# A mixture-of-experts decoder block: the token listing as an fp32r product with the gate in two columns, and the bias product over 128 partitions

### Which function is being tuned?

```python
logits = (x @ w_router) + b_router
top_v, top_e = lax.top_k(logits, 4)
gates = jax.nn.softmax(top_v, axis=-1)
...
# for each expert e, on the tokens routed to it
h = x[toks] @ w_up[e] + b_up[e]          # (tokens, 1024) @ (1024, 2048)
gt, lin = jnp.split(h, 2, axis=-1)
gt = jnp.minimum(gt, 7.0); lin = jnp.clip(lin, -7.0, 7.0)
act = gt * jax.nn.sigmoid(1.702 * gt) * (lin + 1.0)
y = act @ w_down[e] + b_down[e]          # (tokens, 1024) @ (1024, 1024)
y = y * row_gate[:, None]                # summed into the tokens' rows
```

### What was edited?

The listing's operands (`onehot`, `info`) become fp32r. The gate no longer goes into one column but into two, the rounded gate and what the rounding left, and VectorE adds the two columns after the product. The offset SKIP of the indices goes from 4096 to 2048. The bias operands (`bup`, `sel`) grow from 64 to 128 partitions; the added rows are zeroed by GpSimd before the experts begin and the selector is zero there. The order in which the gate table is written changes a little, with a signal of its own.

```diff
--- before.py
+++ after.py
@@ -28,7 +28,7 @@
 LIMIT, ALPHA, EPS = 7.0, 1.702, 1e-6
 NEG = -1e30
 TAKEN = -3e38
-SKIP = 4096.0
+SKIP = 2048.0
 BLK = 128
 NB = SEQ // BLK
 RAW, SPLIT = 8, 3
@@ -88,7 +88,7 @@
         w_hi = sb("w_hi", [P, SPLIT, 2048], F32R)
         w_lo = sb("w_lo", [P, SPLIT, 2048], F32R)
         pos = sb("pos", [P, NT, NB * NE])
-        info = sb("info", [P, NT, NE, 3])
+        info = sb("info", [P, NT, NE, 4], F32R)
         st = sb("st", [P, 2, 16])
         flag = sb("flag", [P, 1], I32)
         brt = sb("brt", [P, NE])
@@ -160,15 +160,15 @@
             s_sb = sb("s_sb", [P, D], F32, s2)
             a_hi = sb("a_hi", [P, NK, P], F32R, s2)
             sb("under_r_hi", [P, 128], F32, s2)
-            onehot = sb("onehot", [P, NT, BLK], F32, s2)
+            onehot = sb("onehot", [P, NT, BLK], F32R, s2)
             xg = sb("xg", [P, D], F32, s2)
             x_hi = sb("x_hi", [P, 2, NK, P], F32R, s2)
             x_lo = sb("x_lo", [P, 2, NK, P], F32R, s2)
             sb("under_rl", [P, 512], F32, s2)
-            bup = sb("bup", [64, 2048], F32R, s2)
+            bup = sb("bup", [P, 2048], F32R, s2)
             y_sb = sb("y_sb", [P, D], F32, s2)
             a_lo = sb("a_lo", [P, NK, P], F32R, s2)
-            sel = sb("sel", [64, P], F32R, s2)
+            sel = sb("sel", [P, P], F32R, s2)
             pos_e = sb("pos_e", [P, NT], F32, s2)
             gidx = sb("gidx", [P, 1], I32, s2)
             didx = sb("didx", [P, 2, 1], I32, s2)
@@ -228,6 +228,7 @@
         gtp_done, gthi_done, gtlo_done = sem("gtp_done"), sem("gthi_done"), sem("gtlo_done")
         bdhi_done, bdlo_done, bd_done, bias_done = (sem(n) for n in ("bdhi_done", "bdlo_done", "bd_done", "bias_done"))
         xg_clear, tri_done = sem("xg_clear"), sem("tri_done")
+        info_done, bz_done = sem("info_done"), sem("bz_done")
         tab_done, flag_done = sem("tab_done"), sem("flag_done")
         buphi_done, bup_done = sem("buphi_done"), sem("bup_done")
 
@@ -422,6 +423,9 @@
                     if m >= 2 * len(POOL_J):
                         wait(ptap_done, m - 2 * len(POOL_J) + 1)
                     nc.gpsimd.tensor_tensor(acc[:, j, :], acc[:, j, :], prod[m % 2], ALU.add).then_inc(ptap_done, 1)
+            wait(ptap_done, (TAPS - 1) * len(POOL_J))
+            wait(pv_done, 4 * HEADS)
+            nc.gpsimd.memset(bup[64:P, :].bitcast(F32), 0.0).then_inc(bz_done, 1)
 
             def run(b):
                 s0 = b * NE
@@ -431,6 +435,7 @@
 
                     if isinstance(e, int) and e == 0 and isinstance(b, int):
                         wait(rlog_done, 1)
+                        wait(bz_done, 1)
                         nc.gpsimd.memset(xg[:, :], 0.0).then_inc(xg_clear, 1)
                         wait(tab_done, 1)
                         pool.sem_inc(pos_e_in)
@@ -458,7 +463,7 @@
 
                         c = base if isinstance(e, int) and e == 0 else up_chunk(base, e - 1, UPC, isinstance(e, int) and e == 1)
                         wait(used, c)
-                    nc.gpsimd.tensor_copy(sel[:, :], cst[0:64, bass.ds(EYE + e, 1)].broadcast_to([64, P])).then_inc(sel_in, 1)
+                    nc.gpsimd.tensor_copy(sel[:, :], cst[:, bass.ds(EYE + e, 1)].broadcast_to([P, P])).then_inc(sel_in, 1)
 
                 def scatter(e, par):
 
@@ -633,7 +638,7 @@
 
             nc.scalar.activation(tri_r[:, :], cst[:, TRI:TRI + 2 * P], ACT.Copy).then_inc(tri_done, 1)
             act.wait_ge(s_bup, 32)
-            nc.scalar.activation(bup[:, :], bup_raw, ACT.Copy).then_inc(buphi_done, 1)
+            nc.scalar.activation(bup[0:64, :], bup_raw, ACT.Copy).then_inc(buphi_done, 1)
             act.wait_ge(s_bdn, 32)
             nc.scalar.activation(bdn_hi[:, :], bdn_raw, ACT.Copy).then_inc(bdhi_done, 1)
             act.wait_ge(s_wr, 32)
@@ -1096,12 +1101,13 @@
             link(V.tensor_tensor(ex, ex, chosen, ALU.mult))
             link(V.reduce_sum(tot, ex, AX.X))
             link(V.reciprocal(tot, tot))
-            V.tensor_tensor(info[:, :, :, 2], ex, bc(tot.unsqueeze(2)), ALU.mult)
-            V.tensor_scalar(gt, cum, float(SEQ), -float(SEQ) - SKIP, ALU.mult, ALU.add)
-            V.tensor_scalar(info[:, :, :, 0], bc(cst[:, TOK:TOK + NT].unsqueeze(2)), -SKIP, None, ALU.add)
             V.tensor_tensor(twin[:, :, 0, :], ex, bc(tot.unsqueeze(2)), ALU.mult)
             link(V.tensor_tensor(twin[:, :, 1, :], ex, bc(tot.unsqueeze(2)), ALU.mult))
-            V.tensor_tensor(info[:, :, :, 1], gt, bc(cst[:, TOK:TOK + NT].unsqueeze(2)), ALU.add).then_inc(gates_done, 1)
+            V.tensor_scalar(gt, cum, float(SEQ), -float(SEQ) - SKIP, ALU.mult, ALU.add).then_inc(gates_done, 1)
+            link(V.tensor_copy(info[:, :, :, 2], twin[:, :, 0, :]))
+            V.tensor_scalar(info[:, :, :, 0], bc(cst[:, TOK:TOK + NT].unsqueeze(2)), -SKIP, None, ALU.add)
+            V.tensor_tensor(info[:, :, :, 1], gt, bc(cst[:, TOK:TOK + NT].unsqueeze(2)), ALU.add)
+            V.tensor_tensor(info[:, :, :, 3], twin[:, :, 0, :], info[:, :, :, 2].bitcast(F32), ALU.subtract).then_inc(info_done, 1)
 
             dve.wait_ge(pos_done, 1)
             V.tensor_scalar(work[:, 64:96], ps[:, 1, 128:160], 1.0, None, ALU.mult)
@@ -1139,7 +1145,7 @@
                         dve.wait_ge(xg_in, 16 * (s0 + e))
                     V.tensor_scalar(gidx[:, :], ps[:, 6, 0:1], SKIP, None, ALU.add)
                     V.tensor_scalar(didx[:, par, :], ps[:, 6, 1:2], SKIP, None, ALU.add)
-                    V.tensor_copy(gate[:, par, :], ps[:, 6, 2:3]).then_inc(idx_done, 1)
+                    V.reduce_sum(gate[:, par, :], ps[:, 6, 2:4], AX.X).then_inc(idx_done, 1)
 
                 def x_lo_copy(e, par):
                     for q in range(2):
@@ -1543,7 +1549,7 @@
 
                     pe.wait_ge(oh_done, s0 + e + 1)
                     for t in range(NT):
-                        i = mm(ps[:, 6, 0:3], onehot[:, t, :], info[:, t, bass.ds(e, 1), :].rearrange("p o c -> p (o c)"),
+                        i = mm(ps[:, 6, 0:4], onehot[:, t, :], info[:, t, bass.ds(e, 1), :].rearrange("p o c -> p (o c)"),
                                start=(t == 0), stop=(t == NT - 1))
                     i.then_inc(list_done, 1)
 
@@ -1613,6 +1619,8 @@
 
                 if isinstance(b, int):
                     pe.wait_ge(bup_done, 1)
+                    pe.wait_ge(bz_done, 1)
+                    pe.wait_ge(info_done, 1)
                 else:
                     pe.wait_ge(atlo_done, 2 * s0)
                 listing(0)
```

### What did one profiled run look like?

The page is one execution under the profiler, slowest core; times in us unless marked ns, Lnnn a source line. Parts: engine busy times, 40 slices in busy tenths (PEclk is TensorE's granted clock), DMA queues, the critical chain, the costliest instruction groups (busy, mean ns, idle before and its releaser), DMA issues.

```text
span 1735.9 us, 20814 instructions
## 1 busy us (share of the span) xinstructions
PE 1572.3 (91%) x6960; PEld 1255.5 (72%) x6960; DVE 1429.0 (82%) x1320; ACT 1052.1 (61%) x902; POOL 385.7 (22%) x320
## 2 busy tenths in 40 slices
PE   6795789888999999999999999999999999999786
PEld 5674667776777777777777777777777777777565
DVE  4599995567888888888888888888888888888675
ACT  4235654246766666666676666666667666666544
POOL 0045870012222222222222222222222222220000
PEclk9896558778999999999999999999999999999989
DMA  6121000557888989999988999998998889999551
GB/s 228 49 73 48 1 1 22 216 186 270 324 323 329 333 327 339 332 326 330 341 324 324 331 338 333 338 334 327 333 339 326 326 334 337 330 352 334 203 206 49
DMA packets 93284, 456.37 MB, mean 263 GB/s; under 512 B 13225, under 2 KB 13881, under 8 KB 60409
## 3 DMA queue, kind: packets, MB, share of 16 engines
q1 hardware_dynamic: 83664, 438.19, 68.9%
q0 software_dynamic: 9216, 16.80, 2.5%
q10 hardware_dynamic: 360, 0.86, 0.2%
HBM read 451.60 MB, written 20.97 MB: 272 GB/s over the span
## 4 chain that ended last, share of the span: by engine, by line
PE 63%; DVE 23%; issue 7%; ACT 5%; DMA 1%; SPq 0%; ACTq 0%; DVEq 0%
PE ps L1303 19%; PE ps L1307 18%; PE ps L1305 17%; DVE w_lo L847 6%; ACT w_hi L510 4%; DVE reg_a L964 3%; DVE g_sb L1159 2%; DVE l_sb L1161 2%; PE ps L1595 2%; DVE work L934 2%; PE ps L1560 2%; PE ps L1553 2%; PE ps L1546 2%; DVE m L933 1%; DVE h L1247 1%
## 5 line engine op out<-in xcount | busy, mean ns | idle before, releaser
L847 DVE TENSOR_TENSOR w_lo<-raw_a,w_hi 128x2048 fp32r<-128x2048 f32 (+1 forms) x204 | 464.4, 2291 | 119.0 <-ACT w_hi L510 118.9
L510 ACT ACTIVATE w_hi<-raw_a 128x2048 fp32r<-128x2048 f32 (+1 forms) x208 | 397.5, 1914 | 250.6 <-PE ps L1307 248.5
L847 DVE TENSOR_TENSOR w_lo<-raw_b,w_hi 128x2048 fp32r<-128x2048 f32 x192 | 437.1, 2290 | 87.1 <-ACT w_hi L510 87.1
L510 ACT ACTIVATE w_hi<-raw_b 128x2048 fp32r<-128x2048 f32 x192 | 367.8, 1916 | 198.1 <-PE ps L1307 196.4
L1303 PE MATMUL ps<-w_hi,x_hi 128*128 128x512 f32 x1024 | 293.0, 408 | 2.8 <-DVE w_lo L847 2.8
L1307 PE MATMUL ps<-w_hi,x_lo 128*128 128x512 f32 x1024 | 282.1, 397 | 0.0
L1305 PE MATMUL ps<-w_lo,x_hi 128*128 128x512 f32 x1024 | 281.8, 397 | 0.0
L1307 PEld LDWEIGHTS ps<-w_hi,x_lo 128*128 128x128 f32 x1024 | 193.5, 189 | 47.0
L1305 PEld LDWEIGHTS ps<-w_lo,x_hi 128*128 128x128 f32 x1024 | 193.4, 189 | 46.2
L1303 PEld LDWEIGHTS ps<-w_hi,x_hi 128*128 128x128 f32 x1024 | 184.0, 190 | 49.9 <-issue 10.6
L1303 PE MATMUL ps<-w_hi,a_hi 128*128 128x512 f32 x512 | 165.4, 404 | 56.9 <-DVE w_lo L847 51.8
(11 more groups left out here) (224 smaller groups left out, 1937.7 us busy)
## 6 DMA issues: line engine op xcount, KB each, us to landing
raw_a<-in_w_up_dram SPq DMA_DIRECT2D x128, 1024.0 KB, 6.6
raw_b<-in_w_up_dram SPq DMA_DIRECT2D x128, 1024.0 KB, 6.6
raw_a<-in_w_down_dram SPq DMA_DIRECT2D x64, 1024.0 KB, 6.0
raw_b<-in_w_down_dram SPq DMA_DIRECT2D x64, 1024.0 KB, 6.0
raw_a<-in_w_in_dram SPq DMA_DIRECT2D x4, 1024.0 KB, 5.5
raw_a<-in_w_out_dram SPq DMA_DIRECT2D x4, 1024.0 KB, 5.0
raw_b<-y_rows SPq DMA_DIRECT2D x4, 1024.0 KB, 5.1
raw_a<-y_rows SPq DMA_DIRECT2D x4, 1024.0 KB, 5.8
```

The source lines that it names most:

```text
L510: nc.scalar.activation(w_hi[:, slot[1], 0:width], raw[:, 0:width], ACT.Copy).then_inc(hi_done, 1)
L847: V.tensor_tensor(w_lo[:, slot, 0:width], raw[:, 0:width], w_hi[:, slot, 0:width].bitcast(F32), ALU.subtract).then_inc(lo_done, 1)
```

### What were the times without the change?

| | |
|---|---|
| time, median of 3 runs | 1736.61 us (1736.38 to 1738.38) |
| span of the profiled execution | 1735.9 us |
| PE busy | 1572.3 us (91%) |
| DVE busy | 1429.0 us (82%) |
| ACT busy | 1052.1 us (61%) |
| POOL busy | 385.7 us (22%) |
| chain that ended last | PE 63%, DVE 23%, issue 7%, ACT 5%, DMA 1% |
| moved by DMA | 456.37 MB, mean 263 GB/s |

### What was predicted before the run?

TensorE was taken to bound the expert loop; 0.66 to 0.76 us for each of 32 experts is 21 to 24 us, plus about 1 us from the first listing: 1712 to 1715, taken as 1713.5 us, range 1707 to 1725.

### What happened to the run time?

Faster: a run takes 0.65% less time than it did.

The changed kernel takes 1726.97 us, median of 4 runs (1722.81 to 1728.88), against 1737.49 us (1736.38 to 1738.78) of the kernel before beside it: ratio 0.9935, 95% interval 0.9921 to 0.995. The change gives 10.5 us; 23 us were forecast, and the time lies outside the stated range, on the slow side.

What follows compares the result with a forecast made beforehand.

Steps and rivals of the forecast that it cites:

- TensorE sets the pace, with one wait for a low part per expert that stays the same: Expert loop: TensorE paces; from 500 to 1500 us it waits 25 times, 1.7 us each, at the last down chunk.
- The listing as fp32r is one pass in place of two and saves 0.40 us an expert: Listing on TensorE: four fp32 products are eight passes, 0.10 us each; fp32r removes four, 0.40 us an expert.
- The first listing: Listing made at the low clock: shortening it was to give about 1 us more, once.
- The bias product loses 0.26 us of changing from 128 to 64 rows and back, perhaps 0.1 us more: Bias product on TensorE: 0.26 us of row switching should vanish, perhaps with 0.1 us more in the group behind.
- loop and semaphore work: Rival for the gap at the bias: it stays, only the listing's 13 us remain, 1723 us; no separate chance given.
- The sum, 0.66 to 0.76 us an expert: Listing and bias savings together on TensorE, for each of 32 experts: 21 to 24 us.
- What the two products lose comes off the cycle whole: Both products lie in TensorE's unbroken stretch from last down chunk to up chunks, so their savings should shorten the cycle fully.
- VectorE's sum of two columns, GpSimd's clear of the added rows and the wider selector lie off the path: Added work on VectorE and GpSimd, and the wider selector, were taken to lie off the path.
- The strongest way to the other side: Weight stream or VectorE's splits cannot come sooner: 1737 us, or 1741 if wider operands slow GpSimd and VectorE; slower 0.02.

### Why was the prediction wrong?

The forecast was 1713.5 us, 23 us faster; the changed kernel took 1726.97 us against 1737.49, 10.5 us faster.

**Main cause.** With the starts in the old order the change is worth some 28 us (1736.89 to 1708.95), and 18 of them were given back by a gather. The gather is the GpSimd instruction that fetches the next expert's token rows; its indices come from the listing, and TensorE transposes the rows after the sixth up chunk. The shorter listing brought a subtraction on VectorE ahead of it, the "split" that makes the low part of the next weight chunk. In the kernel before, the gather began 0.17 us ahead of that split and its instruction took 1.0 us; in the changed one the split begins 0.26 us ahead, and the gather's instruction ends only 0.9 us after the split does, 2.9 us in all. The rows land a median of 10.0 us after the gather's start, from 6.5, and TensorE wants them after 9.65 us, from 10.09. So it waits: the mean cycle of an expert is 39.16 us, where it is 38.63 without such a wait, and 0.53 us times 29 cycles is 15.4 us.

Shown by holding that one split back in the changed kernel until after the gather's start: 1708.95 us instead of 1726.97, gather 1.01 us, every cycle from the fifth gather on 38.63 us, with all of the change in place. (Of these 18.0 us, 15.3 lie in the 29 cycles; in the two traces 1.2 us lie ahead of the first gather, 0.2 in the first two cycles and 1.3 behind the last gather.) And shown the other way round in the kernel before: a memset of 0.95 us on GpSimd ahead of the gather, which puts the gather 0.07 us behind the split, made its instruction 3.11 us long and the kernel slower (ratio 1.0044, 1.0027 to 1.0062), while one of 0.52 us, which left it 0.15 us ahead, cost nothing (0.9997, 0.9987 to 1.0006). Neither the new operands nor the fp32r type make the gather long: the changed kernel with only the listing back in fp32 keeps all the others and has a gather of 1.02 us and no wait for its rows, and the one with the split held back has the fp32r listing and a gather of 1.01 us.

**Point by point.**

- *TensorE sets the pace, with one wait for a low part per expert that stays the same.* Right: that wait is 1.7 us before and after, and stays 1.7 us in the changed kernel with the split held back.
- *The listing as fp32r is one pass in place of two and saves 0.40 us an expert.* Right: four records instead of eight, 0.36 us instead of 0.80; with the listing's part alone (bias product over 64 rows as before) the undisturbed cycle is 39.01 us instead of 39.45. The first listing, made once at a granted clock of 0.50, went from 1.77 to 0.91 us to the next product's start, near the 1 us that was put down for it.
- *The bias product loses 0.26 us of changing from 128 to 64 rows and back, perhaps 0.1 us more.* Right, with the 0.1 us: the stretch up to the product behind it went from 1.67 to 1.39 us and the group behind from 1.03 to 0.94; with the bias part alone (listing back in fp32) every cycle is 39.08 us, 0.37 us less, and the time 1725.45 us. So the gap was not loop and semaphore work, for which 1723 us had been named; that the measured time lies near that figure is chance. The Trainium skill, in "TensorEngine Tiling (Array Packing)", section "Key Properties", states that changing the tiling mode drains TensorE; these 0.37 us, with products of the same number and length, agree with it.
- *The sum, 0.66 to 0.76 us an expert.* Right in size: the undisturbed cycle fell by 39.45 - 38.63 = 0.82 us, and the changed kernel with the split held back gained 27.9 us (1736.89 to 1708.95). The estimate was even a little small.
- *What the two products lose comes off the cycle whole.* This step failed: the undisturbed cycle became 0.82 us shorter, but the mean cycle only 0.29, from 39.45 to 39.16. The products' only wait from 500 to 1500 us in the kernel before was the one for the low part, and the forecast put a wait for the gathered rows at nothing. It asked whether VectorE's splits and the weight stream could keep up, but not what else starts around the listing. The gather hangs on TensorE's end of the first up chunk, ahead of the listing; the next split hangs on the end of the second, behind it. What lies between was shortened by 0.44 us, and the two starts had been 0.17 us apart.
- *VectorE's sum of two columns, GpSimd's clear of the added rows and the wider selector lie off the path.* Right: all three are in the changed kernel with the split held back. The sum's instruction takes 0.15 us as the copy did, the selector's 1.31 us as before.
- *The strongest way to the other side: the splits or the weight stream cannot come sooner.* It did not happen: from 500 to 1500 us the DMA moves 339 GB/s in the changed kernel with the split held back, against 332 before, and the wait for a low part stays 1.7 us.

The two parts do not add, since the long gather comes with the listing's part. The bias part alone has a ratio of 0.9934 (0.9917 to 0.995), the listing's part alone 0.9962 (0.995 to 0.9973), both together 0.9935 (0.9921 to 0.995), and both with the split held back 0.9844 (0.9827 to 0.986).

The Trainium skill, in "SBUF — State Buffer", section "Who interferes with whom", says that a VectorE instruction with two inputs in SBUF contends with a GpSimd instruction that reads SBUF, that the port pair which they share is an exclusive lock, and that the order of issue decides who blocks. The traces of all eight kernels agree with it as far as the gather is concerned: the split has two inputs in SBUF, the gather takes its indices from SBUF, and its instruction is 1.0 us where it is first and ends 0.9 us after the split where it is second. The other way round no block shows: a split that begins 0.17 us after the gather, inside its 1.0 us, takes the same 2.29 us. The same section also has it that a `tensor_tensor`, which the split is, did not stall a DMA in a probe, and infers the reason; for this gather the measured 2.9 to 3.1 us in place of 1.0 decide. That the lock is the cause of the order effect is the page's account; the runs here show the effect of the order alone.

**What stays open.** Of the 3.5 us by which the rows land later in the changed kernel (6.5 to 10.0), 1.9 are the instruction. The other 1.6 us come after it, and they differ: from the instruction's end to landing it is 5.5 us before, 5.9 in the changed kernel with the split held back, 6.0 with the listing's part alone, 7.1 in the changed kernel. With a long gather and the bias product over 64 rows only 4 experts of 25 waited in the profiled execution, with the one over 128 rows 21. The weight transfers may be the reason, but no run here separates them.

### What carries over to other kernels?

Before a piece of work on the pacing engine is shortened, list what is released by that engine ahead of the piece and what behind it, and how far apart those starts are on engines that can hold each other off; a distance smaller than what is cut out may change its sign. For a gather issued from GpSimd, look at which VectorE instruction begins around it and set the order with a wait, as here on a signal that comes a little after the gather's start: one added wait was worth 18 us of 1727. And when two parts of a change are timed apart, look at each one's undisturbed cycle beside its time: a part can save what was forecast and still hide it behind another part's wait.

### What did the runs show of the hardware?

- A gather's instruction on GpSimd took 1.0 to 1.1 us when it began at least 0.13 us ahead of a 2.29 us subtraction on VectorE with both inputs in SBUF (once 0.05 us ahead, 1.10 us), and 2.9 to 3.2 us when it began at least 0.07 us behind it; in the gathers shown it then ended 0.88 to 0.89 us after the subtraction's end. The subtraction took 2.29 us in either order.
- Between the indices' signal and the gather's start lies 1.0 us without recorded work on GpSimd. A memset of 0.52 us fitted into it for nothing, and one of 0.95 us moved the gather by 0.26 us (to 1.27 us behind the signal).
- A semaphore increment written behind the gather in GpSimd's program released VectorE 0.08 us before the gather's recorded start, so it does not order anything after the gather.
- Four products over 64 rows between products over 128 rows cost 0.37 us more an expert than the same four over 128 rows.
